# Decays of the chunked mLSTM spread by DMA, the sample step as a ninth chunk, and a new order of attention units, in a hybrid decoder step

### What does this kernel compute?

```python
def mlstm_chunk(carry, xs):
    C, n, m = carry
    q, k, v, ig, lf = xs
    b = jnp.cumsum(lf, axis=1)
    log_d = b[:, :, None, :] - b[:, None, :, :] + ig[:, None, :, :]
    log_d = jnp.where(causal[None, :, :, None], log_d, -jnp.inf)
    ...
    d_w = jnp.exp(log_d - m_t[:, :, None, :])
    a = jnp.einsum('bthd,bshd->btsh', q, k) * d_w
    num = jnp.einsum('btsh,bshd->bthd', a, v) + inter_w[..., None] * jnp.einsum('bthk,bhkv->bthv', q, C)
    ...
    C_new = decay[..., None, None] * C + jnp.einsum('bsh,bshk,bshv->bhkv', w_s, k, v)
```

### What was edited?

The decay rows go to DRAM once (`decays_store`), and each chunk's rows are loaded into all 128 partitions by a broadcast transfer into one of two buffers (`decays_load`). GpSimd masks them with `affine_select`. The state update writes banks 2 and 3, ahead of the numerators. The sample tokens become the ninth element of the same loop, without the barrier between. The value cache copies are issued in the feed-forward part. The units of the prompt's attention (a pair of heads and a block of queries) run in pairs of a long and a short one.

```diff
-        UNITS = [(p, qb) for p in range(NP) for qb in range(NC)]
+        UNITS = [(p, qb) for p in range(NP) for i in range(NC // 2) for qb in ((NC - 1 - i, i) if p else (i, NC - 1 - i))]
...
-        lb = cut(SC, 0, H, P)
+        lb = cut(XW, TT * AW + N + AW, H, P), cut(SC, 0, H, P)
+        DECAYS = nc.dram_tensor("decays_dram", [TT, H, P], F32, kind="Internal").ap()
...
-        def decays_tensor(pe, c, n):
...
         def chunk_tensor(pe):
-            decays_tensor(pe, 0, P)
             scores_tensor(pe, 0, P)
-            for c in range(NC):
+            for c in range(TT):
                 if c:
                     pe.wait_ge(c_state, c)
+                    pe.wait_ge(c_inter_read, c)
+                if c == 2:
...
+                if c < NC:
+                    for p in range(NP):
+                        mm = nc.tensor.matmul(PS[:, 6 + p // 2, ...], qk[:, p, c * P:(c + 1) * P], cst[:, p, :], ...)
+                    mm.then_inc(c_inter, 1)
+                else:
+                    sample_inter_tensor(pe)
+                if c < NC:
+                    pe.wait_ge(c_kw, c + 1)
+                    for p in range(NP):
+                        mm = nc.tensor.matmul(PS[:, 2 + p // 2, ...], kw[:, p * P:(p + 1) * P], v1[:, c, ...], ...)
+                    mm.then_inc(c_upd, 1)
                 if c:
                     pe.wait_ge(c_cat, c)
-                num_tensor(pe, c, P)
+                num_tensor(pe, c, rows_of(c))
+                if c + 1 < TT:
+                    scores_tensor(pe, c + 1, rows_of(c + 1))
+                if c == NC:
+                    pe.wait_ge(c_inter_read, c + 1)
+                    sample_update_tensor(pe, 0)
+                    sample_update_tensor(pe, 1)
+                turn_h_tensor(pe, c, rows_of(c))
...
         def chunk_scalar(act, chunks):
...
-                if c < NC:
-                    cache_copy(act, c, 1)
...
         def chunk_pool(pool, chunks):
...
+                if c < NC:
+                    pool.wait_ge(lb_landed[c % 2], 16 * (c // 2 + 1))
+                    nc.gpsimd.affine_select(out=lb[c % 2], in_=lb[c % 2], pattern=[[0, H], [1, P]], base=0, channel_multiplier=-1,
+                                            compare_op=ALU.is_ge, fill=NEG).then_inc(c_l, 1)
...
+        def decays_store(sp):
+            sp.wait_ge(gate_rows, ROWS_READY)
+            with nc.allow_non_contiguous_dma(reason="rows of one head"):
+                for e in range(2):
+                    place_rows = slice(4 * e, 4 * e + 4)
+                    sp.dma_start(DECAYS[0:NC, place_rows, :].rearrange("c j t -> j c t"),
+                                 gu[e:H:2, 0:SEQ].rearrange("j (c t) -> j c t", t=P)).then_inc(decays_stored, 16)
+                    sp.dma_start(DECAYS[NC, place_rows, 0:NS], gu[e:H:2, SEQ:N]).then_inc(decays_stored, 16)
+            sp.wait_ge(decays_stored, 64)
+
+        def decays_load(sp, c):
+            if c >= 2:
+                sp.wait_ge(c_a, c - 1)
+            n = P if c < NC else NS
+            sp.dma_start(lb[c % 2][0:n, :, 0:n], DECAYS[c][:, 0:n].partition_broadcast(n)).then_inc(lb_landed[c % 2], 16)
...
         def chunk_vector(dve):
 
-            chunk_logits(dve, 0, P, causal[:, :])
             chunk_weights(dve, 0, P)
-            for c in range(NC):
+            for c in range(TT):
+                n = rows_of(c)
+                if c == 2:
+                    sample_rows_put(dve)
                 dve.wait_ge(c_inter, c + 1)
-                chunk_inter(dve, c, P)
+                chunk_inter(dve, c, n)
                 nc.vector.memset(SMALL[:, 42:43], 0.0).then_inc(c_inter_read, 1)
-                state_decay(cst, c)
-                if c + 1 < NC:
-                    chunk_logits(dve, c + 1, P, causal[:, :])
-                chunk_output(dve, c, P)
-                dve.wait_ge(c_upd, c + 1)
-                state_add(cst, 6, c_state)
-                if c + 1 < NC:
-                    chunk_weights(dve, c + 1, P)
-                chunk_place(dve, c, P, c * P)
+                if c < NC:
+                    state_decay(cst, c)
+                    dve.wait_ge(c_upd, c + 1)
+                    state_add(cst, 2, c_state)
+                if c + 1 == NC:
+                    sample_logits(dve)
+                if c == NC:
+                    dve.wait_ge(c_kw, TT)
+                    sample_mask(dve, 0)
+                    sample_mask(dve, 1)
+                chunk_output(dve, c, n)
+                if c + 1 < TT:
+                    chunk_weights(dve, c + 1, rows_of(c + 1))
+                chunk_place(dve, c, n, c * P)
...
         def ffn_scalar(act, nb, q0):
 
             for i in range(nb):
+                if (q0 + i) % 2 == 0 and (q0 + i) // 2 < DB:
+                    cache_copy(act, (q0 + i) // 2, 1)
...
             sp.wait_ge(phase_done, 4 * PH["gates"])
+            decays_load(sp, 1)
             sample_state_load(sp)
+            for chunk in range(2, TT):
+                decays_load(sp, chunk)
+            sp.wait_ge(c_kw, NC)
             load_k(sp, 0)
```

More of the change, by code:

```diff
@@ L77, in constants @@
         "restart": restart,
-        "head_sel": np.repeat(np.eye(H), P, axis=1),
         "pair_sel": (head[:, None] == (2 * np.arange(NP)[:, None] + np.arange(P)[None] // HD).reshape(1, -1)),
@@ L643, in logits @@
                 dve.wait_ge(s_ready, u + 1)
-                if qb == 0:
+                if u % NC == 0:
                     dve.wait_ge(tab_landed[p % 2], 16 * (p // 2 + 1))
@@ L736, in build @@
         ML0 = VPAD + TT * H * V1W
-        head_sel = cut(XN, ML0, H, P)
         pair_sel = cut(XN, ML0 + 1024, NP, P)
@@ L787, in ml_tables @@
             with nc.allow_non_contiguous_dma(reason="small tables"):
-                for dst, src in ((head_sel[0:H].rearrange("p a b -> p (a b)"), A["head_sel"]),
-                                 (pair_sel[0:H].rearrange("p a b -> p (a b)"), A["pair_sel"]),
+                for dst, src in ((pair_sel[0:H].rearrange("p a b -> p (a b)"), A["pair_sel"]),
                                  (causal, A["causal"]), (sample_causal[0:NS], A["sample_causal"]),
@@ L1008, in columns @@
                         mm.then_inc(cols_turned, 1)
-                pe.wait_ge(ml_landed, 16 * 5)
+                pe.wait_ge(ml_landed, 16 * 4)
                 for p in range(NP):
@@ L1072, in m_store @@
                 stored(sp.dma_start(O["m_s"].rearrange("b h -> h b"), m_out[0:H, 1:1 + DB]))
-        lb = cut(SC, 0, H, P)
+        lb = cut(XW, TT * AW + N + AW, H, P), cut(SC, 0, H, P)
+        DECAYS = nc.dram_tensor("decays_dram", [TT, H, P], F32, kind="Internal").ap()
+        decays_stored = sem("decays_stored")
+        lb_landed = [sem(f"lb_landed{i}") for i in range(2)]
         la2 = cut(SC, 1024, H, P), cut(SC, 2048, H, P)
@@ L1134, in turn_h_tensor @@
             mm.then_inc(c_ht, 1)
+        rows_of = lambda c: P if c < NC else NS
         def chunk_tensor(pe):
-            decays_tensor(pe, 0, P)
             scores_tensor(pe, 0, P)
-            for c in range(NC):
+            for c in range(TT):
                 if c:
                     pe.wait_ge(c_state, c)
[L1142 to L1145, removed]
-                if c + 1 < NC:
-                    pe.wait_ge(c_l, c + 1)
-                    decays_tensor(pe, c + 1, P)
+                    pe.wait_ge(c_inter_read, c)
+                if c == 2:
+                    pe.wait_ge(n_landed, 16)
+                    nc.tensor.transpose(PS[:, 7, 480:512], n_rows[0:DB * NP, :], IDENT[0:DB * NP, 0:DB * NP]).then_inc(n_turned, 1)
+                    pe.wait_ge(n_put, 1)
+                if c < NC:
+                    for p in range(NP):
+                        mm = nc.tensor.matmul(PS[:, 6 + p // 2, (p % 2) * 2 * V1W:(p % 2 + 1) * 2 * V1W], qk[:, p, c * P:(c + 1) * P],
+                                              cst[:, p, :], start=True, stop=True)
+                    mm.then_inc(c_inter, 1)
[4 more added lines that the diff above has]
+                    for p in range(NP):
+                        mm = nc.tensor.matmul(PS[:, 2 + p // 2, (p % 2) * 2 * V1W:(p % 2 + 1) * 2 * V1W], kw[:, p * P:(p + 1) * P],
+                                              v1[:, c, p * 2 * V1W:(p + 1) * 2 * V1W], start=True, stop=True)
+                    mm.then_inc(c_upd, 1)
@@ L1159, in chunk_tensor @@
-                mm.then_inc(c_upd, 1)
-                turn_h_tensor(pe, c, P)
+                num_tensor(pe, c, rows_of(c))
[6 more added lines that the diff above has]
+                turn_h_tensor(pe, c, rows_of(c))
         def chunk_scalar(act, chunks):
@@ L1165, in chunk_scalar @@
                 act.wait_ge(c_l, c + 1)
-                if c < NC:
-                    cache_copy(act, c, 1)
                 for h in range(H):
-                    x = lb[0:n, place(h), 0:n]
+                    x = lb[c % 2][0:n, place(h), 0:n]
                     last = nc.scalar.activation(x, x, ACT.Exp, bias=cols[0:n, c, 2, h:h + 1])
```

(66 more changed lines are left out.)

### Where does the old version spend its time?

One profiled execution on the slowest core, in us unless ns is written; L12 is line 12 of the kernel. 1 busy time (PEld: TensorE's weight loads), 2 busy tenths in 40 slices (PEclk: granted clock), 3 DMA queues, 4 the chain that ended last, 5 costly groups with the idle time before them and its releaser, 6 DMA issues.

```text
span 2050.4 us, 30328 instructions
## 1 busy us (share of the span) xinstructions
PE 1951.4 (95%) x13210; PEld 1840.9 (90%) x13210; DVE 940.7 (46%) x1619; ACT 424.3 (21%) x804; POOL 70.7 (3%) x79
## 2 busy tenths in 40 slices
PE   8998998999897889999999999999999999999997
PEld 7996657999886569999977999999999999999997
DVE  5324774566376447882244235333333333333354
ACT  5013771001221351210043112100000000000026
POOL 0000003000011300300000000000000000000000
PEclk9999999999887999999999999999999999999998
DMA  6115902111165972151244111111111111111112
GB/s 221 49 31 181 317 1 56 41 41 33 57 213 193 411 291 62 51 164 36 108 167 144 31 41 42 51 31 52 46 47 33 49 52 41 36 39 58 36 36 88
DMA packets 165625, 188.61 MB, mean 92 GB/s; under 512 B 15663, under 2 KB 153423, under 8 KB 160794
## 3 DMA queue, kind: packets, MB, share of 16 engines
q1 hardware_dynamic: 164282, 157.89, 23.5%
q10 hardware_dynamic: 1248, 29.36, 3.8%
HBM read 170.46 MB, written 50.33 MB: 108 GB/s over the span
## 4 chain that ended last, share of the span: by engine, by line
PE 88%; DVE 4%; ACT 3%; DMA 2%; issue 1%; SPq 0%; DVEq 0%; ACTq 0%
PE psum L257 65%; PE psum L268 2%; PE psum L2307 2%; PE psum L593 2%; PE psum L618 1%; PE psum L1907 1%; PE psum L1420 1%; PE psum L604 1%; PE psum L1928 1%; PE psum L1124 1%; PE psum L1114 1%; PE psum L277 1%; PE psum L1435 1%; ACT wide L697 1%; PE psum L1941 1%
## 5 line engine op out<-in xcount | busy, mean ns | idle before, releaser
L257 PE MATMUL psum<-x_lo,weights_hi 128*128 128x384 f32 (+1 forms) x2208 | 488.6, 329 | 0.0
L257 PE MATMUL psum<-x_hi,weights_hi 128*128 128x384 f32 (+1 forms) x2016 | 448.4, 330 | 8.6 <-DVE weights_lo L210 4.8
L257 PE MATMUL psum<-x_hi,weights_lo 128*128 128x384 f32 (+1 forms) x2016 | 445.4, 329 | 0.0
L208 DVE CAST weights_hi<-weights_raw 128x1024 fp32r<-128x1024 f32 (+1 forms) x138 | 92.3, 669 | 700.2 <-PE psum L257 676.6
L257 PEld LDWEIGHTS psum<-x_lo,weights_hi 128*128 128x128 f32 x2208 | 379.0, 189 | 0.0
L257 PEld LDWEIGHTS psum<-x_hi,weights_hi 128*128 128x128 f32 x2016 | 345.2, 188 | 9.5 <-issue 5.3
L257 PEld LDWEIGHTS psum<-x_hi,weights_lo 128*128 128x128 f32 x2016 | 345.4, 188 | 0.0
L210 DVE TENSOR_TENSOR weights_lo<-weights_raw,weights_hi 128x1024 fp32r<-128x1024 f32 (+1 forms) x138 | 162.0, 1174 | 4.8
L2223 ACT ACTIVATE scratch<-scratch 128x1088 f32<-128x1088 f32 x22 | 24.5, 1113 | 418.3 <-DVE scratch L2237 418.3
L257 PE MATMUL psum<-hidden_hi,weights_hi 128*128 128x384 f32 (+1 forms) x432 | 95.3, 328 | 0.0
L257 PE MATMUL psum<-hidden_lo,weights_hi 128*128 128x384 f32 (+1 forms) x432 | 95.2, 328 | 0.0
(11 more groups left out here) (363 smaller groups left out, 2451.9 us busy)
## 6 DMA issues: line engine op xcount, KB each, us to landing
weights_raw<-in_w_in_dram SPq DMA_DIRECT2D x28, 512.0 KB, 3.8
work<-in_cache_win_k_dram SPq DMA_DIRECT2D x6, 2048.0 KB, 12.3
weights_raw<-in_w_gate_dram SPq DMA_DIRECT2D x22, 512.0 KB, 3.8
weights_raw<-in_w_up_dram SPq DMA_DIRECT2D x22, 512.0 KB, 3.9
work<-in_cache_win_v_dram ACTq DMA_DIRECT2D x5, 2048.0 KB, 11.1
weights_raw<-in_w_down_dram SPq DMA_DIRECT2D x24, 384.0 KB, 3.5
weights_work<-in_cache_mem_k_dram SPq DMA_DIRECT2D x8, 1024.0 KB, 4.9
work<-in_cache_mem_v_dram SPq DMA_DIRECT2D x8, 1024.0 KB, 8.0
```

The costliest lines, as they stand in the source:

```text
L208: nc.vector.tensor_copy(whi[:, w, 0:nk, :], raw[:, w, 0:nk, :]).then_inc(w_high, 1)
L257: mm = nc.tensor.matmul(PS[:, 3 * s + c, 0:n], w[:, slot, k0 + k], x[part][:, k0 + k, t0:t0 + n], start=(k == 0 and w is whi and part == 0 ...
```

### How fast was the old version?

| | |
|---|---|
| median of 3 runs | 2052.54 us (2050.45 to 2054.78) |
| the profiled execution | 2052.22 us, span 2050.4 us, mean granted clock 0.97 |
| busy | PE 95%, DVE 46%, ACT 21%, POOL 3% |
| 200 to 280 us (attention of the prompt), 80 us | PE 75.99 us, DVE 57.70, ACT 57.26 |
| 280 to 320 us (its end), 40 us | PE 32.94 us, DVE 25.75, ACT 21.85 |
| 551 to 640 us (chunks), 89 us | PE 78.03 us, DVE 62.46, ACT 21.64, POOL 11.72; granted clock 0.84; DMA share 0.60 |
| 640 to 665 us (sample element), 25 us | PE 19.04 us, DVE 14.59; granted clock 0.64; DMA share 0.55 |
| 674 to 760 us (window attention), 86 us | PE 75.52 us; DMA share 0.88, 352 GB/s |
| 1100 to 2040 us (feed-forward and around), 940 us | PE 927.79 us; granted clock 0.99; DMA share 0.16 |

### What was expected?

The prediction took the chunk stage to be bound by a chain from chunk to chunk through PE and DVE's state add. Savings of 20 + 9 + 2 + 3 = 34 us gave 2018 us, range 2002 to 2034.

### Did it help?

The edit saved 1.1% of the run time.

The changed kernel takes 2029.42 us (median of 5 runs, 2024.99 to 2032.48) against 2052.54 us before (5 runs, 2042.71 to 2054.78): a ratio of 0.9891, 95% interval 0.987 to 0.9912, or 23 us less. The profiled execution took 2030.76 us, span 2028.9 us.

A forecast was written before the change was run, and what follows sets the result against it.

The forecast's parts named there:

- a ring that runs through TensorE: Chunk stage, 554 to 636 us: each chunk follows the other through PE's products and update, then DVE's state add.
- Attention, 3 us: Prompt attention: the paired unit order should shorten its drain, PE being busy 33 of 40 us; 3 us saved.
- Sample element, 9 us: Behind the chunks: no barrier with its 2.27 us load, scores, weights and mask beside the last chunk; 9 of 27 us saved.
- Value cache copies, no cost and no gain: Copies moved under the feed-forward products, where DMA is busy a sixth of the time: no cost.
- Window attention, nothing given back: Stage after the sample element, close to its DMA limit: moves as a whole and gives nothing back.
- The spread transfers and the mask fit beside a chunk: Chunk stage: 512 KB transfer two chunks ahead, then mask (2 us) and exponentials (2.45 us); 4.5 us fit beside 7.4 us.
- Eight chunks, 20 us, and the start, 2: Chunk stage: 7.4 us a chunk instead of 9.9 saves 20 us over eight; start of the first chunk saves 2 us.
- the 9.9 us: Chunk stage before the change: time from one chunk's inter product to the next, from which the forecast subtracted.
- the 7.4 forecast: Chunk stage after: 9.9 us less 1.98 for the decay spread and about 0.5 for waiting, estimated 7.4 us a chunk.
- The step on the update: Chunk stage: update ahead of the numerators, so the state add runs beside them; about 0.5 us less waiting a chunk.

### Why was the prediction right, and which term was mis-sized?

The forecast was 2018 us, from 34 us saved: 20 in eight chunks, 9 in the sample element, 2 at the start of the first chunk, 3 in the attention. Measured were 2029.42 us, 23 us saved, inside the range of 2002 to 2034. The main cause of the gain is the one named: the chunk stage is a ring that runs through TensorE, and the spread products, 2 us a chunk, left it. With these products alone put back (their result unread) the kernel took 2041 us, and the stretch from the first product of the stage to the sample element's inter product went from 70.5 back to 85.1 us of the 88.1 before. The granted clock was 0.80 in that execution against 0.86, so what part of the 14.6 us is the clock's is not told apart. The second cause is the sample element, whose state rows, scores and mask now come beside the chunks. That VectorE lost its mask addition (1.2 us a chunk) in the same change was not tried alone.

- **Attention, 3 us.** Not resolved, and not tried alone. The chunk stage starts 1.0 us earlier in the one trace after (553.0 us from the start); in five other executions of kernels with the same code up to there it started at 545.7 to 552.1 us, and in two with the old order at 553.6 and 554.1. The attention itself, from the landing of its bias to its last product, took 131.5 to 133.5 us with the new order (six executions) and 133.7 with the old (two): 0.2 to 2.2 us less, and not 3.
- **Sample element, 9 us.** It saved 8: 6.5 ahead of its inter product, 1.5 behind it. With the load of the state's rows alone put back behind the chunks, 6.1 us stood ahead of the inter product again; but the load took 4.6 us in that execution and 2.3 before, where the sample's own decay and score products stood behind it. So the parts of the 6.5 are not told apart.
- **Value cache copies, no cost and no gain.** Right: moved alone in the kernel before they give a ratio of 0.9998 (0.9972 to 1.0024).
- **Window attention, nothing given back.** Right: 94.7 us before, 93.3 after.
- **The spread transfers and the mask fit beside a chunk.** Right for their length: the transfer of 512 KB lands in 3.6 us, the mask takes 1.09 to 1.25 us where I put 2. What the step left out is whom the mask meets, below.
- **Eight chunks, 20 us, and the start, 2: the mis-sized term.** Together they saved 11.1 us. First chunk and start saved 6 (17.8 us from the first product to the second chunk's inter product before, 11.75 after). But the chunks behind it went from 9.4 us to 8.3 on average, not from 9.9 to 7.4, and the last one lost 1.7.

Four things are in that gap. First, the 9.9 us was read from one chunk, and it held products at half rate (scores of 2.01 us; in the chunks of 8.44 us they take 1.16). Its granted clock was 0.83. The mean of six chunks before is 56.64 / 6 = 9.4 us; at a clock of 1.00 a chunk took 8.44.

Second, not all that left TensorE left the ring. At a clock of 1.00 the fastest chunk after took 6.71 us, 1.7 less than 8.44, where the step took off 1.98 for the products and 0.5 for the wait for the state. These are the two chunks, before and after, in the stretches view (bounds, length, busy time of PE, PEld, DVE, ACT, POOL, granted clock, DMA share, GB/s):

```profile
620.05:628.49 8.44, 7.94 (x69) 7.05 (x69) 7.63 (x20) 2.45 (x8) 1.07 (x2) 1.00 0.36 124
```

```profile
607.95:614.66 6.71, 5.29 (x54) 5.01 (x53) 6.35 (x19) 2.45 (x8) 2.26 (x2) 1.00 0.28 60
```

TensorE's busy time fell from 7.94 to 5.29 us and VectorE's stands at 6.35 of 6.71: TensorE now waits for VectorE's output, 1.42 us at the end of this chunk.

Third, the decay of the state on VectorE, 0.42 us for a half, took 1.2 us in five of the chunks, where it met GpSimd's mask or key product. The trace reads as a wait and not as a slower pace: the half that began at 585.61, 0.2 us behind a mask that ended at 586.55, ended at 586.83. The Trainium skill, page "SBUF — State Buffer", section "Who interferes with whom", says that a VectorE instruction with two SBUF inputs contends with a GpSimd instruction that reads SBUF, and that the later one blocks. The trace agrees: the decay has two such inputs and took 1.22 us, while the state add, which reads PSUM and SBUF, took 1.00 us both beside the key product and without it. Where the half came first, by 0.01 us in the run with the spread products put back, it took 0.43 us and the mask 1.37 instead of 1.09. At a clock of 1.00 a chunk with such a meeting took 7.52 us in two other runs, 0.8 more than 6.71. With mask and key product left out of chunks 1 to 7 both halves took 0.42 or 0.43 us in all but the last of these chunks, the chunks from the fourth to the seventh took 6.72 us, and the kernel 2018.7 us.

Fourth, the clock. In the profiled execution after the change, the same inter products took 1.06 us in some chunks and 1.94 to 2.10 in others, the two levels of 2.4 and 1.2 GHz; the granted clock of the stretch was 0.86. TensorE had lost 2.0 us of work a chunk and waited up to 2.2 us for VectorE in its place. With five unread products in that wait the granted clock was 0.97, the stretch 65.9 us instead of 70.5 and the chunks from the fourth to the sixth 7.52 us. But the same chunk loop, with only the sample rows' load moved, had a granted clock of 0.92 in another execution and was 2.5 us quicker over the eight chunks, and in the kernel before TensorE was busy for 78 of 88 us at a clock of 0.83. So how much the clock takes differs from run to run, and what sets each single fall is left open.

That 7.52 us comes close to the 7.4 forecast is luck: the forecast began from a chunk that was too long and took too much off it, and at a clock of 1.00 such a chunk saved 0.9 us and not 2.5.

The step on the update, that ahead of the numerators it saves about 0.5 us of waiting a chunk, is right in itself. With the update back behind the scores, and the mask no longer waiting for it, chunks took 7.30 us at a clock of 1.00, 0.6 more than the 6.71. What the step left out is that the early update released GpSimd's work just as the decay began, and the 0.8 us of that meeting outweigh it: with the update late no half of the decay behind the first chunk was long, and the stretch was 65.4 us, 5 less, at a clock of 0.95 against 0.86. That run changed two things, the order of the update and the mask's wait; an early update with a mask that does not wait for it was not tried.

The theory that I had formed from the trace after, that VectorE had become the ring and would hide a third of TensorE's time, gave 9 us for the spread products, and they cost 14.6 of the stretch. The size fell. The mechanism is open, since no chunk of that run had a clock of 1.00. In the changed kernel, at the full clock, the numerators end 0.1 us ahead of VectorE's state add where both halves of the decay are short (611.66 and 611.75), and 0.9 ahead where one is long (586.98 and 587.86).

### What carries over to other kernels?

When work leaves an engine that is on the path, look at what the engine then waits for and whether its clock holds: here 2.65 us less of TensorE's busy time made a chunk 1.7 us shorter at the full clock, since VectorE was the next to fill it. Work moved to GpSimd is cheap by itself, but where it is released sets which VectorE operation it meets, 0.8 us a chunk here; put it beside operations that read PSUM. Take the length of a repeated step from several repeats, and see which of them ran at full rate, before subtracting from it.

### What did the runs show of the hardware that was not expected?

- GpSimd's select over 128x1024 elements took 1.09 us alone, its multiply over half as many 1.04 us.
- A broadcast of 4 KB to 128 partitions (512 KB written) landed in 3.6 us, as a plain load of 512 KB does (3.8 us).
- Inter products of 1.06 and of 2.10 us stand a chunk apart in one execution, and the whole time of one kernel varies by 1 to 21 us between runs. The Trainium skill, page "TensorE: Matmul & The Clock Gate", section "What's actually happening", knows two levels of the clock, half and full; the factor of two agrees.
